# Expert blocks turned by VectorE: into PSUM pairs instead of SBUF

**Profile.** The page is one execution under the profiler, slowest core; times in us unless marked ns, Lnnn a source line. Parts: engine busy times, 40 slices in busy tenths (PEclk is TensorE's granted clock), DMA queues, the critical chain, the costliest instruction groups (busy, mean ns, idle before and its releaser), DMA issues.

```text
span 1056.3 us, 20475 instructions
## 1 busy us (share of the span) xinstructions
PE 1031.3 (98%) x6739; PEld 926.0 (88%) x6739; DVE 842.8 (80%) x1578; ACT 456.8 (43%) x658; POOL 450.2 (43%) x332
## 2 busy tenths in 40 slices
PE   8999999999999999999999999997999999999996
PEld 7878898899999999999999999834888888888885
DVE  4475457787999999988888888414999999999887
ACT  4374534444443434444444444202445454444442
POOL 3910000038888888888888888872000000000000
PEclk9999999999999999999999999998999999999998
DMA  9875679644766668887778787698888889988772
GB/s 315 249 277 192 230 263 315 218 139 84 144 139 142 138 136 170 192 171 161 175 169 173 167 171 167 145 321 279 271 270 271 264 270 270 269 268 270 240 242 100
DMA packets 155252, 223.06 MB, mean 211 GB/s; under 512 B 48592, under 2 KB 101136, under 8 KB 155216
## 3 DMA queue, kind: packets, MB, share of 16 engines
q1 hardware_dynamic: 117776, 221.17, 66.6%
q0 software_dynamic: 37440, 1.43, 10.3%
HBM read 204.59 MB, written 17.96 MB: 211 GB/s over the span
## 4 chain that ended last, share of the span: by engine, by line
PE 45%; POOL 38%; issue 8%; DVE 4%; DMA 2%; ACT 1%; SPq 0%; POOLq 0%; DVEq 0%; ACTq 0%
POOL expert_weights L510 38%; PE ps L1462 29%; PE ps L1365 14%; DVE w_lo L992 1%; DMA expert_weights<-gw,cell 1%; DMA w_raw<-in_w_in_dram 1%; PE ps L1254 1%; ACT w_hi L633 1%; PE ps L1232 1%; DMA v_raw<-in_peer_v_dram 0%; DVE small L754 0%; PE ps L1242 0%; DVE v_lo L1098 0%; DVE xres L1154 0%; DVE xres L1140 0%
## 5 line engine op out<-in xcount | busy, mean ns | idle before, releaser
L510 POOL DMA_INDIRECT expert_weights<-gw,cell x256 | 412.3, 1611 | 251.3 <-DVE gw L979 168.5
L1406 PE MATMUL ps<-act_hi,uT_hi 128*128 128x256 f32 x1024 | 294.9, 288 | 0.0
L1406 PE MATMUL ps<-act_hi,uT_lo 128*128 128x256 f32 x1024 | 289.9, 283 | 0.0
L1406 PE MATMUL ps<-act_lo,uT_hi 128*128 128x256 f32 x1024 | 289.7, 283 | 0.0
L719 ACT ACTIVATE v_hi<-v_raw 128x512 fp32r<-128x512 f32 x256 | 147.7, 624 | 210.3 <-PE ps L1462 160.9
L1406 PEld LDWEIGHTS ps<-act_lo,uT_hi 128*128 128x128 f32 x1024 | 196.6, 192 | 0.0
L1406 PEld LDWEIGHTS ps<-act_hi,uT_hi 128*128 128x128 f32 x1024 | 196.6, 192 | 0.0
L1406 PEld LDWEIGHTS ps<-act_hi,uT_lo 128*128 128x128 f32 x1024 | 196.3, 192 | 0.0
L1098 DVE TENSOR_TENSOR v_lo<-v_raw,v_hi 128x512 fp32r<-128x512 f32 x256 | 164.9, 686 | 17.8 <-ACT v_hi L719 17.7
L1462 PE MATMUL ps<-v_hi,hid_hi 128*128 128x512 f32 x464 | 144.8, 392 | 6.0 <-DVE hid_lo L1115 6.0
L1060 DVE STREAM_TRANSPOSE uT_raw<-u_raw 128x1024 f32<-128x1024 f32 x63 | 136.5, 2167 | 13.6 <-PE ps L1406 13.5
(11 more groups left out here) (171 smaller groups left out, 1436.2 us busy)
## 6 DMA issues: line engine op xcount, KB each, us to landing
v_raw<-in_peer_v_dram SPq DMA_DIRECT2D x152, 512.0 KB, 4.5
u_raw<-in_peer_u_dram SPq DMA_DIRECT2D x65, 512.0 KB
u_raw<-in_peer_u_dram SPq DMA_DIRECT2D x252, 128.0 KB
w_raw<-in_w_in_dram SPq DMA_DIRECT2D x8, 2048.0 KB, 8.9
expert_weights<-zeros SPq DMA_DIRECT2D x16, 1024.0 KB, 11.9
g_in<-expert_weights SPq DMA_DIRECT2D x104, 128.0 KB, 3.6
w_raw<-in_peer_wq_dram SPq DMA_DIRECT2D x4, 2048.0 KB, 10.4
w_raw<-in_w_out_dram SPq DMA_DIRECT2D x2, 2048.0 KB, 9.7
```

What stands on the lines that cost most here:

```text
L510: pool.indirect_dma_start(out=table_cells, out_offset=bass.IndirectOffsetOnAxis(ap=cell[:, t, k:k + 1], axis=0), in_=gw[:, t, k:k + 1], in ...
L1406: ins = pe.matmul(ps[:, bank, 0:T], (uT_hi, uT_hi, uT_lo)[part][:, slot, k, :], (act_hi, act_lo, act_hi)[part][:, k, :], start=(k == 0 and ...
```

**Starting point.**

| what | value |
| --- | --- |
| time, median of 3 runs | 1054.69 us (1054.55 to 1058.62) |
| the profiled execution's own time | 1058.16 us |
| its span | 1056.3 us |
| busy share of TensorE, VectorE, ScalarE, GpSimd | 98%, 80%, 43%, 43% |
| VectorE's turns, L1060, x63 | 136.5 us, 2167 ns each, 13.6 us of idle time before them, 13.5 of it on TensorE's products |
| VectorE's subtractions from SBUF, L1065, x63 | 75.8 us, 1204 ns each, 14.7 us before them on ScalarE's `uT_hi` |
| TensorE's matmuls of the rounds, L1406, x1024 for each part | idle before them 0.0 us |
| TensorE's fills, L1448, x96 | 43.2 us, 0.9 us of waiting for transfers |
| TensorE's longest wait from 360 to 735 us | 5.5 us (2 waits) for `hid_lo`, at the first blocks behind the fills |

**Computes.**

```python
def peer_layer(x, wq, subkeys1, subkeys2, u_tab, v_tab):
    def block(xt):
        ...
        vals, pos = lax.top_k(cand, PEER_TOPK)
        ...
        ids = e1 * PEER_N_KEYS + e2
        g = jax.nn.softmax(vals, axis=-1)
        a = jnp.einsum('td,thkd->thk', xt, u_tab[ids])
        hid = (jax.nn.gelu(a.astype(jnp.float32)) * g).astype(xt.dtype)
        return jnp.einsum('thk,thkd->td', hid, v_tab[ids])
    return lax.map(block, xb).reshape(b, s, d)
```

**Modification.** VectorE writes a turned block into two PSUM banks, not into `uT_raw`, which lay in the same SBUF bytes as `uT_lo`. Slots 1 and 3 use banks 2 and 3, slot 2 banks 0 and 1. ScalarE's rounding and VectorE's subtraction read the PSUM pair. The wait ahead of a turn, for the products that read `uT_lo` of that slot before, is replaced by one for an earlier subtraction, and for slot 2 also by one for the gelu that reads bank 0 or 1.

```diff
-    uT_raw = sb("uT_raw", [P, 4, KD, P], 185 * K1)
...
+    def turned_into(r, slot):
+
+        return 6 if slot == 0 else (2, 0)[(r + slot + 1) % 2]
...
-        def round_turned(turned, slot):
+        def round_turned(turned, banks, slot):
             act.wait_ge(s["u_turned"], turned)
             act.activation(uT_hi[:, slot].rearrange("p a b -> p (a b)"),
-                           uT_raw[:, slot].rearrange("p a b -> p (a b)"), ACT.Copy).then_inc(s["uT_hi_done"], 1)
+                           ps[:, banks:banks + 2, :].rearrange("p a b -> p (a b)"),
+                           ACT.Copy).then_inc(s["uT_hi_done"], 1)
...
-        def turn(n, slot, landed):
-
+        def turn(n, r, slot, landed):
+
+            banks = turned_into(r, slot)
             dve.wait_ge(s[f"u_in{slot}"], landed)
-
-            dve.wait_ge(s["a_done"], n - 3)
-            dve.transpose(uT_raw[:, slot].rearrange("p k (c i) -> p c k i", c=NQ),
+            dve.wait_ge(s["uT_lo_done"], n - (1 if slot == 3 or (r, slot) == (0, 1) else 3 if slot == 0 else 2))
+            if (r, slot) == (0, 2):
+
+                dve.wait_ge(s["act_done"], n - 2)
+            dve.transpose(free(ps[:, banks, :], (Q, NQ), (P, KD), (1, Q)),
                           u_raw[:, slot, :].rearrange("p (c j k) -> p c k j", c=NQ, k=KD)).then_inc(s["u_turned"], 1)
-
-        def rest_turned(n, slot):
-            dve.wait_ge(s["uT_hi_done"], n + 1)
-            dve.tensor_tensor(uT_lo[:, slot].rearrange("p a b -> p (a b)"),
-                              uT_raw[:, slot].rearrange("p a b -> p (a b)"),
-                              uT_hi[:, slot].rearrange("p a b -> p (a b)").bitcast(F32), ALU.subtract) \
-                .then_inc(s["uT_lo_done"], 1)

         with dve.Fori(0, ROUNDS) as i:
             n = GROUP * i + NPRE
             for k in range(1, GROUP):
                 before = 8 * NPRE if k == 1 else 0
-                turn(n + k, k, 16 * NQ * i + (before + 16 * NQ))
+                turn(n + k, 0, k, 16 * NQ * i + (before + 16 * NQ))
                 if k == 1:
                     rest_uT(n, 6, 0)
                 else:
-                    rest_turned(n + (k - 1), k - 1)
-            rest_turned(n + (GROUP - 1), GROUP - 1)
+                    rest_uT(n + (k - 1), turned_into(0, k - 1), k - 1)
+            rest_uT(n + (GROUP - 1), turned_into(0, GROUP - 1), GROUP - 1)
```

More of the change, by code:

```diff
@@ L698, in _ @@
             else:
-                round_turned(1, 1)
+                round_turned(1, turned_into(0, 1), 1)
             gelu(n, n % 2, block_of(n))
@@ L704, in main_step @@
             if k < 2:
-                round_turned((GROUP - 1) * i + (k + 2), k + 2)
+                round_turned((GROUP - 1) * i + (k + 2), turned_into(0, k + 2), k + 2)
             elif not tail:
@@ L709, in main_step @@
                 else:
-                    round_turned((GROUP - 1) * i + GROUP, 1)
+                    round_turned((GROUP - 1) * i + GROUP, turned_into(0, 1), 1)
             else:
```

**Estimate beforehand.** The prediction put the added waits on TensorE's path, through the chain of gelu, turn and subtraction in each round. Its sum was 1054.7 + 26 - 3 = 1077.5 us, range 1069 to 1086, with 0.88 for slower by over 0.5%.

**Outcome.** Run time went up by 2.7%.

The changed kernel takes 1084.47 us (median of 4 runs, 1083.64 to 1087.81), the kernel before 1056.65 us beside it (4 runs, 1054.55 to 1059.22). The ratio is 1.0267, 95% interval 1.0249 to 1.0286: 27.8 us slower. The profiled execution's span is 1081.8 us (1056.3 before).

A forecast was written before the change was run, and what follows sets the result against it.

The forecast's parts named there:

- The main cause: In the rounds, slot 2's turn waits for the fourth block's gelu, starting 3.4 us later; TensorE then waits for slot 1's remainder.
- The size per round: TensorE's stall from the late slot 1 remainder: 1.15 to 1.35 us per round, 24 to 28 us over 21 rounds.
- What comes back: Behind the fills, scatters no longer gate the stage and a stretched scatter may vanish: 3 us back of TensorE's 5.5 us wait.
- the sum of +23 us: Whole kernel: 26 us of stalls in the rounds less 3 us back behind the fills, written as 1077.5 us.
- VectorE's work hardly changes: In the rounds, VectorE's subtraction takes about 1.19 us from PSUM as with an SBUF copy; only the waits change.
- The other side, 1049 us from the scatters' gain alone: If VectorE ran late enough that the gelu is always done, only the scatters' gain, up to 5.5 us, remains: 1049 us.

**Why the prediction was right, and by how much it was off.**

**The main cause, as forecast: a wait that only the first round needs, made in every round.** The turn of slot 2 (VectorE's transpose of the third block of a round) now waits until the gelu of the last block of the round before is done. TensorE then has one block in hand, 2.88 us long (24 matmuls 0.12 us apart). Counted from that block's first matmul, the gelu ends after 0.68 us, the turn begins 0.14 us later, the subtraction 2.03 us after that; it takes 1.2 us, and TensorE's next matmul follows after 0.13 us. That is 4.18 us, 1.30 us more than the block gives TensorE to do. TensorE waits in each of 21 rounds, the late block delays the next gelu, and nothing catches up. Rounds went from 12.42 to 13.80 us, and 21 x 1.38 = 29.0 us is nearly all of the 29.3 us by which the first expert product grew. With the wait set to a value that is met for good in the first round, and all else as changed, the kernel took 1055.84 us against 1057.08 of the kernel before; with the wait alone added to the kernel before it took 1083.8 us. Waiting for the matmuls in place of their gelu cut the round to 13.30 us and the time to 1074.97 us.

**The size per round: 1.15 to 1.35 us forecast, 1.38 measured.** The forecast let the turn begin 0.04 us behind the gelu's end and TensorE start as soon as the subtraction ended. Measured, the turn began 0.14 us behind the gelu and the matmul 0.13 us behind the subtraction (614.20 against 614.07); and after such a wait the second triple of matmuls starts 0.44 us behind the first, not 0.36. The turn itself took 0.07 us less than forecast (2.03 against 2.1 us). These are small, but they come 21 times.

**What comes back: 3 us forecast, 1.6 measured.** The second product is 2.0 us shorter, the stretch between the rounds and it 0.4 us longer. The forecast had GpSimd's scatters gate the stage behind the fills, where TensorE waited 5.5 us in two waits, and took 3 us of that back. That they no longer gate it was right, but they had gated little. In the first wait (4.7 us) VectorE stood for the scattered weights 0.5 us only; the rest went to the first blocks of `v` and VectorE's work, and TensorE still waits 4.2 us there. The second wait (0.8 us) is gone. In the kernel before, the transfers of the weights were issued at 724.58 us, when the last scatter had landed, and the next transfers of `v` stood behind them in the same queue, at 726.61 us. In the changed kernel these were issued at 749.72 us, before the last fill was done.

So the sum of +23 us (26 - 3; 1054.7 + 23 is 1077.7 us, where the forecast wrote 1077.5) became +27.8 us, and 1084.47 us lies near the upper end of the range, 1069 to 1086. The mechanism was right; the term that was mis-sized is the stall per round, and a little the gain behind the fills.

**VectorE's work hardly changes: right.** A turn took 2132 ns into PSUM and 2167 into SBUF, a subtraction 1206 against 1204. The small difference of the turns does not belong to PSUM: with the wait alone added (SBUF) a turn took 2150 ns, with the wait met once (PSUM) 2155. The loss of the old wait, for the products that had read `uT_lo`, did no harm either: with the new wait met once, TensorE's rounds were those of the kernel before.

**The other side, 1049 us from the scatters' gain alone, is not there either.** In the kernel with the wait met once, the last scatter was issued at 706.57 us, before the change at 720.13, 13.6 us earlier; the kernel gained 1.2 us. The wait that its first round still meets made the first expert product 1.2 us longer than before, and the second product was about 1.9 us shorter. The timeline of that kernel behind the fills, whose last four matmuls start at 723.47 us and later, shows what took the gate over:

```profile
724.62 1.15 ACT L723 ACTIVATE v_hi<-v_raw 128x512 fp32r<-128x512 f32 x2 [43.85 <-DMA v_raw<-in_peer_v_dram]
725.35 2.61 DVE L1098 TENSOR_TENSOR v_lo<-v_raw,v_hi 128x512 fp32r<-128x512 f32 x4 [3.00 <-ACT v_hi L723]
...
727.87 0.42 DVE L1108 TENSOR_TENSOR g_in<-H,g_in 128x256 f32<-128x256 f32 x1
...
729.13 1.00 PE L1462 MATMUL ps<-v_hi,hid_hi 128*128 128x512 f32 x2 [3.71 <-DVE hid_lo L1115]
```

The transfer of the first block of `v` ends at 724.6; VectorE then makes the remainders of two blocks and only then the weighted hidden values, with no wait for the weights. In the kernel before, VectorE waited for those weights only 0.5 us beyond that same work:

```profile
726.70 0.42 DVE L1108 TENSOR_TENSOR g_in<-H,g_in 128x256 f32<-128x256 f32 x1 [0.50 <-DMA g_in<-expert_weights]
```

A gate that another one stands close behind is worth no more than the distance between the two.

**What to carry to other kernels.**

A wait on the newest result of the engine that sets the pace closes a loop through every engine that stands between, and the loop's length becomes the round: add it up (here gelu, turn and subtraction against one block of matmuls) before adding the wait. If only the first pass through a loop needs it, wait for the constant of that pass.

**What the hardware showed beside that.**

A scatter of GpSimd that starts while VectorE subtracts with both operands in SBUF is held until that subtraction is all but over, and one that starts while VectorE subtracts with one operand in PSUM is not. From the kernel before with the wait alone (SBUF, rounds of 13.7 us), timelines of VectorE and of GpSimd:

```profile
601.44 2.46 DVE L1067 TENSOR_TENSOR uT_lo<-uT_raw,uT_hi 128x1024 fp32r<-128x1024 f32 x2
```

```profile
603.04 2.28 POOL L510 DMA_INDIRECT expert_weights<-gw,cell  x1 [0.30 <-issue]
605.62 1.54 POOL L510 DMA_INDIRECT expert_weights<-gw,cell  x1 [0.30 <-issue]
...
616.75 2.27 POOL L510 DMA_INDIRECT expert_weights<-gw,cell  x1 [0.30 <-issue]
...
630.47 2.28 POOL L510 DMA_INDIRECT expert_weights<-gw,cell  x1 [0.30 <-issue]
```

And from the changed kernel (PSUM, rounds of 13.8 us):

```profile
602.44 2.41 DVE L912 TENSOR_TENSOR uT_lo<-ps,uT_hi 128x1024 fp32r<-128x1024 f32 x2
```

```profile
603.21 1.54 POOL L513 DMA_INDIRECT expert_weights<-gw,cell  x1 [0.30 <-issue]
605.06 1.55 POOL L513 DMA_INDIRECT expert_weights<-gw,cell  x1 [0.30 <-issue]
```

With SBUF operands a scatter that starts inside the subtractions (603.04 in 601.44 to 603.90) takes 2.28 us; with a PSUM operand one that starts inside them (603.21 in 602.44 to 604.85) takes its usual 1.54. The two kernels have nearly the same rhythm, so it is not the rhythm. And in the changed kernel with the wait met once, whose rounds are 12.42 us as in the kernel before, 58 scatters start inside a subtraction from PSUM, and none takes over 1.56 us.

In the two kernels with SBUF operands, the one before and the one with the wait alone, 63 scatters start inside a subtraction from SBUF. Each is longer than the usual 1.54 us by what is then left of the subtraction, less about 0.12 us: 2.60 us with 1.18 us left (at 436.13 us of the kernel before), 2.28 us with 0.86 us left (at 603.04 us, shown above), 1.67 us with 0.25 us left.

A scatter that starts during a turn is not stretched in either (1.55 us at 611.17 with SBUF, 1.54 us at 601.36 with PSUM). The Trainium skill, on the page "SBUF — State Buffer", section "Who interferes with whom", says that a VectorE instruction with two SBUF inputs contends with a GpSimd instruction that reads SBUF, and that one with at most one SBUF input, outside the modes that use two ports, does not; the traces agree, with 2.28 against 1.54 us.

The 2 us that came back lie in the first 24 matmuls of the second product: from its first matmul to the 25th it is 7.1 us in the changed kernel and 9.1 us before, and from there to the last 310.6 us in both. TensorE had stood nearly idle ahead of them, and its granted clock was low. Busy time of TensorE, granted clock, share and GB/s of the transfers, in stretches of the changed kernel behind its fills:

```profile
751.00:755.40 4.40, 0.24 (x1) 0.99 0.98 352
755.40:758.20 2.80, 2.71 (x6) 0.50 0.97 361
758.20:761.00 2.80, 2.80 (x13) 0.91 0.88 267
```

And in the kernel before:

```profile
728.00:731.00 3.00, 3.00 (x7) 0.50 0.93 309
731.00:734.00 3.00, 2.35 (x6) 0.65 0.99 399
```

In the changed kernel TensorE stood nearly idle from 751 us; the clock then shows 0.50, its 1.2 GHz level, for about 3 us. In the kernel before it was 0.50 from 728 to 731 and still 0.65 from 731 to 734 us, with one more wait (0.82 us) in that stretch. So 0.8 of the 2 us is that wait; that the rest is the longer time at the lower clock fits these rows and was not tested. In the kernel before with the wait alone, and in the changed kernel with the wait for the matmuls, that second wait was gone too, the clock was low for about 7 us (the end of the idle time included) as in the kernel before, and the second product was only 1.0 to 1.4 us shorter than before. Why the clock stayed low longer in some kernels is open, so part of what came back may be luck.
